# A decoder layer's first stage re-divided between ScalarE and VectorE, and the last output-projection unit moved into the delta stage

## The edit

In the first stage ScalarE normalizes tiles 0, 3 and 5 (as x times rstd plus a shift of minus mean times rstd, which VectorE computes as one column). Tile 1, the second memory tile, is normalized by VectorE in four column quarters. The first unit's high part is made in two halves, units 0 to 3 have their low parts made in four pieces each, and TensorE waits before each chunk of four (one k of the unit) where it waited for the whole unit. VectorE also weighs the first four memory columns' blocks. Statistics of tiles 2 to 5 stand later in VectorE's list. A load of x rows waits until the second memory tile has landed. The phase `mix_out` is dissolved: its instructions stand at the end of the lists of `delta_values`, and the last query units' loads wait there for the last outputs instead of for the phase.

```diff
@@ -309,6 +309,7 @@
         def sb(name, shape, dt=F32):
             return ctx.enter_context(self.nc.sbuf_tensor(name, shape, dt))
 
+        self.h1_t_at = -(-self.nc.sbuf_base // 32) * 32
         self.act_own = sb("act_own", [P, KD, PAD + OWN])
 
         place = -(-self.nc.sbuf_base // 32) * 32
@@ -429,8 +430,7 @@
         first, last = c < len(accs) // MB, c >= UNITS_MEM - len(accs) // MB
         for i in range(*part):
             k, cols = KQ * (c // 2) + i, slice(i * COLS, (i + 1) * COLS)
-            if i == 0:
-                self.wait_split(pe, c)
+            pe.wait_ge(self.s_lo, PIECES * ORDER[c] + i + 1)
             for n in range(MB):
                 tokens = slice(n * P, (n + 1) * P)
                 for term, (x, w) in enumerate(((hi, w_hi), (lo, w_hi), (hi, w_lo))):
@@ -536,6 +536,7 @@
     W_MEM, B_MEM, W_EMB, B_EMB = range(4)
     FIRST = KEY0
     CLEARED = 12
+    HALF = D // 2
     with phase(nc) as ctx:
         def sb(name, shape, dt=F32):
             return ctx.enter_context(nc.sbuf_tensor(name, shape, dt))
@@ -551,6 +552,10 @@
         s_filled, s_cut = sem("const_filled"), sem("const_cut")
         s_params, s_real, s_chain = sem("params_loaded"), sem("real_loaded"), sem("dve_chain")
         s_row, s_normed = [sem(f"rows_loaded{r}") for r in range(len(rows))], sem("rows_normed")
+        s_first_normed, s_mem_normed = sem("first_tile_normed"), sem("second_tile_normed")
+        s_first_hi, s_shift = sem("first_unit_half_high"), sem("tile_shifts")
+        SHIFTED = (0, 3, 5)
+        shift = sb("ln_shift", [P, len(SHIFTED)])
         s_mem_turned, s_mem_y, s_mem_hi, s_mem_lo = (sem("mem_" + n) for n in ("turned", "weighed", "high", "low"))
         s_turned, s_y, s_x_hi, s_x_lo = (sem("x_" + n) for n in ("turned", "weighed", "high", "low"))
         s_own, s_edges = sem("own_copied"), sem("edges_cleared")
@@ -596,6 +601,7 @@
             load_rows(1)
             sp.dma_start(params[:, :, :], dram["ln_columns"].rearrange("p (i k) -> p i k", i=4)).then_inc(s_params, 16)
             core.load_unit(sp, 0)
+            sp.wait_ge(s_row[1], 16)
             load_rows(2)
             core.load_unit(sp, 1)
             load_rows(3)
@@ -622,6 +628,7 @@
         def _(pe):
             def turn_mem(u):
 
+                pe.wait_ge(s_mem_normed, u // 2 + 1)
                 if u >= BANKS:
                     pe.wait_ge(s_mem_hi, 2 * (u - BANKS + 1))
                 for i in range(2):
@@ -640,9 +647,10 @@
 
             def project(c, part=(0, KQ)):
 
-                if part[0] == 0 and c % 2 == 0:
-                    pe.wait_ge(s_mem_lo, KQ * (c // 2 + 1))
-                core.project_memory(pe, accs, c, mem_hi, mem_lo, part)
+                for i in range(*part):
+                    if c % 2 == 0:
+                        pe.wait_ge(s_mem_lo, KQ * (c // 2) + i + 1)
+                    core.project_memory(pe, accs, c, mem_hi, mem_lo, (i, i + 1))
 
             def turn_memory_keys():
 
@@ -654,16 +662,19 @@
                     mm.then_inc(s_k_turned, 1)
 
             pe.wait_ge(s_cut, 6)
-            pe.wait_ge(s_normed, MB)
-            for u in range(MEM_PAIRS // 2):
+            pe.wait_ge(s_first_normed, 1)
+            turn_mem(0)
+            turn_mem(1)
+            project(0)
+            for u in range(2, MEM_PAIRS // 2):
                 turn_mem(u)
-            project(0)
+            project(1)
             for u in range(MEM_PAIRS // 2, MEM_PAIRS):
                 turn_mem(u)
-            for c in range(1, 4):
+            for c in range(2, 4):
                 project(c)
             pe.wait_ge(s_mem_hi, KD)
-            pe.wait_ge(s_normed, len(tiles))
+            pe.wait_ge(s_normed, TB)
             for c in (4, 5, 6):
                 for k in range(4 * (c - 4), 4 * (c - 3)):
                     turn(k)
@@ -685,6 +696,10 @@
                 if k >= RING:
                     act.wait_ge(s_mem_lo, k - RING + 1)
                 src = mem_bank(k // 2)[:, k % 2, :]
+                if k < KQ:
+                    act.wait_ge(s_mem_y, k + 1)
+                    act.activation(mem_hi[:, k, :], mem_y(k), ACT.Copy).then_inc(s_mem_hi, 1)
+                    return
                 act.activation(mem_y(k), src, ACT.Identity, scale=weight(W_MEM, k), bias=weight(B_MEM, k)).then_inc(s_mem_y, 1)
                 act.activation(mem_hi[:, k, :], src, ACT.Identity, scale=weight(W_MEM, k), bias=weight(B_MEM, k)).then_inc(s_mem_hi, 1)
 
@@ -709,18 +724,32 @@
                 act.wait_ge(s_k_turned, MH // 2)
                 act.activation(core.mk[:, 2 * pair:2 * pair + 2, :], k_bank(pair), ACT.Copy).then_inc(s_k_copied, 1)
 
+            def normalize_shifted(n, signal):
+                i = SHIFTED.index(n)
+                act.wait_ge(s_shift, i + 1)
+                act.activation(row(n), row(n), ACT.Identity, scale=ln.rstd[:, n, :], bias=shift[:, i:i + 1]).then_inc(signal, 1)
+
+            act.preload_act_table_set("exp_and_others")
+            normalize_shifted(0, s_first_normed)
+            hi, first = core.parts(0)[0], core.slot(0)
+            core.wait_loaded(act, 0)
+            act.activation(hi[:, 0:HALF], first[:, 0:HALF], ACT.Copy).then_inc(s_first_hi, 1)
+            mem_parts(0)
+            mem_parts(1)
+            act.activation(hi[:, HALF:D], first[:, HALF:D], ACT.Copy).then_inc(core.s_hi, 1)
+            mem_parts(2)
+            mem_parts(3)
+            core.split_hi(act, 1)
             act.wait_ge(s_params, 16)
-            core.split_hi(act, 0)
-            for k in range(4):
-                mem_parts(k)
-            core.split_hi(act, 1)
             for k in range(4, 12):
                 mem_parts(k)
             core.split_hi(act, 2)
+            normalize_shifted(3, s_normed)
             for k in range(12, KD):
                 mem_parts(k)
             for c in range(3, 5):
                 core.split_hi(act, c)
+            normalize_shifted(5, s_normed)
             for c in (5, 6, 7):
                 core.split_hi(act, c)
                 for k in range(4 * (c - 5), 4 * (c - 4)):
@@ -773,27 +802,61 @@
                 edge = core.act_own[:, :, 0:PAD]
                 dve.tensor_tensor(edge, edge, core.real_edge[:, CORES - 2:CORES - 1, :].to_broadcast([P, KD, PAD]), ALU.mult).then_inc(s_edges, 1)
 
+            def normalize_second(some):
+
+                dve.wait_ge(ln.s_rstd, 2)
+                for i in some:
+                    x = row(1)[:, i * COLS:(i + 1) * COLS]
+                    dve.tensor_scalar(x, x, ln.mean_var[:, 1, 0:1], ln.rstd[:, 1, :], ALU.subtract, ALU.mult).then_inc(s_mem_normed, 1)
+
+            def mem_weigh(some):
+
+                for k in some:
+                    dve.wait_ge(s_mem_turned, k // 2 + 1)
+                    dve.tensor_scalar(mem_y(k), mem_bank(k // 2)[:, k % 2, :], weight(W_MEM, k), weight(B_MEM, k), ALU.mult, ALU.add).then_inc(s_mem_y, 1)
+
+            def shift_of(n):
+
+                i = SHIFTED.index(n)
+                dve.wait_ge(ln.s_rstd, n + 1)
+                dve.scalar_tensor_tensor(out=shift[:, i:i + 1], in0=ln.mean_var[:, n, 0:1], scalar=-1.0, in1=ln.rstd[:, n, :],
+                                         op0=ALU.mult, op1=ALU.mult).then_inc(s_shift, 1)
+
             statistics(0)
+            shift_of(0)
             statistics(1)
-            normalize(0)
-            normalize(1)
-            core.split_lo(dve, 0)
-            mem_low(range(0, 4))
+            normalize_second(range(0, 2))
+            dve.wait_ge(s_first_hi, 1)
+            hi, lo = core.parts(0)
+            for i in range(2):
+                cols = slice(i * PIECE, (i + 1) * PIECE)
+                dve.tensor_tensor(lo[:, cols], core.slot(0)[:, cols], hi[:, cols].bitcast(F32), ALU.subtract).then_inc(core.s_lo, 1)
+            dve.wait_ge(s_params, 16)
+            mem_weigh(range(0, 2))
+            mem_low(range(0, 2))
+            dve.wait_ge(core.s_hi, 1)
+            for i in range(2, 4):
+                core.split_piece(dve, 0, i)
+            mem_weigh(range(2, 4))
+            mem_low(range(2, 4))
+            normalize_second(range(2, 4))
+            for i in range(PIECES):
+                core.split_piece(dve, 1, i)
             statistics(2)
-            mem_low(range(4, 6))
-            core.split_lo(dve, 1)
-            mem_low(range(6, 8))
+            mem_low(range(4, 8))
             normalize(2)
             statistics(3)
+            for i in range(PIECES):
+                core.split_piece(dve, 2, i)
+            shift_of(3)
             mem_low(range(8, 12))
-            normalize(3)
-            core.split_lo(dve, 2)
+            statistics(4)
             mem_low(range(12, KD))
-            statistics(4)
+            for i in range(PIECES):
+                core.split_piece(dve, 3, i)
             normalize(4)
-            core.split_lo(dve, 3)
             statistics(5)
-            normalize(5)
+            shift_of(5)
             core.split_lo(dve, 4)
```

(109 more changed lines are left out.)

## The computation

```python
def layer_norm(x, w, b):
    mu = mean(x); var = mean((x - mu) ** 2)
    return (x - mu) * rsqrt(var + 1e-5) * w + b

h = layer_norm(x, ln_emb_w, ln_emb_b)                 # x (512, 2048)
m = layer_norm(mem, ln_mem_w, ln_mem_b)               # mem (256, 2048)
mk, mv = split(m @ w_mem_kv)                          # w_mem_kv (2048, 1024)
o = concat([gated_delta_rule(h), stick_breaking_attention(h), memory_attention(h, mk, mv)])
h = layer_norm(ALPHA * h + o @ w_out, ln1_w, ln1_b)   # w_out (2048, 2048)
# product-key routing: 16 of 16384 experts for each token and head, rows of two tables gathered
h = layer_norm(ALPHA * h + peer_ffn(h), ln2_w, ln2_b)
```

## Baseline

| | |
|---|---|
| runs | 1034.64, 1051.60, 1038.09 us; median 1038.09 us |
| profiled execution | 1040.7 us; span of its slowest core 1038.9 us (cores 1017.4 to 1038.9 us) |
| busy share of the span | PE 76%, DVE 58%, ACT 24%, POOL 23% |
| DVE busy from 20 to 40 us | 4.74, 4.93, 4.93 and 4.77 us of each 5 us |
| 60 to 80 us | PE and ACT both busy 20 of 20 us |
| 700 to 1000 us (expert gathers) | DMA 0.99 busy at 336 GB/s; PE 131.5 us of 300 busy |
| granted TensorE clock, 25 to 30 us | 0.68 (1.00 from 30 to 35 us) |

### One profiled run, no edit

One profiled execution on the slowest core, in us unless ns is written; L12 is line 12 of the kernel. 1 busy time (PEld: TensorE's weight loads), 2 busy tenths in 40 slices (PEclk: granted clock), 3 DMA queues, 4 the chain that ended last, 5 costly groups with the idle time before them and its releaser, 6 DMA issues. The chain is left out here.

```text
span 1038.9 us, 10102 instructions; the slowest of 8 cores (1017.4 to 1038.9 us)
## 1 busy us (share of the span) xinstructions
PE 787.5 (76%) x3590; PEld 508.5 (49%) x3590; DVE 606.8 (58%) x1222; ACT 253.3 (24%) x562; POOL 240.5 (23%) x202
## 2 busy tenths in 40 slices
PE   2898999999899989999999989943444453535445
PEld 2685777777687756666755489710111010101111
DVE  5973466662455133555343448767676768586556
ACT  3585355544133212211121031101010101010000
POOL 1000111223232300000000017662424243343200
PEclk9899899999999999999998999977666666766767
DMA  9827566723412246353999949999999999999995
GB/s 279 278 93 219 190 198 223 198 96 119 166 41 81 61 163 238 132 211 133 299 330 331 333 189 320 322 344 336 338 331 336 338 336 338 333 333 346 331 359 192
DMA packets 55651, 255.36 MB, mean 246 GB/s; under 512 B 14224, under 2 KB 18608, under 8 KB 27056
## 3 DMA queue, kind: packets, MB, share of 16 engines
q0 software_dynamic: 18432, 134.23, 37.9%
q1 hardware_dynamic: 32992, 117.07, 33.5%
q10 hardware_dynamic: 4176, 3.41, 1.4%
HBM read 245.23 MB, written 9.45 MB: 245 GB/s over the span
## 5 line engine op out<-in xcount | busy, mean ns | idle before, releaser
L2369 PE MATMUL bank<-w_raw,mixes 128*64 128x512 f32 x144 | 92.4, 795 | 109.2 <-ACT mixes L2427 79.6
L421 PE MATMUL bank<-act_hi,w_hi 128*128 128x512 f32 x384 | 157.3, 410 | 0.9 <-PEq L253 0.9
L421 PE MATMUL bank<-act_lo,w_hi 128*128 128x512 f32 x384 | 153.1, 399 | 0.0
L421 PE MATMUL bank<-act_hi,w_lo 128*128 128x512 f32 x384 | 152.6, 397 | 0.0
L2369 PEld LDWEIGHTS bank<-w_raw,mixes 128*64 128x64 f32 x144 | 23.4, 177 | 177.0 <-ACT mixes L2427 91.4
L2524 DVE SCALAR_TENSOR_TENSOR act_hi_raw<-act_hi_raw,h 128x2048 f32<-128x2048 f32 x28 | 64.1, 2291 | 50.2 <-DMA act_hi_raw<-in_peer_u,expert 50.1
L421 PEld LDWEIGHTS bank<-act_hi,w_hi 128*128 128x128 f32 x384 | 73.2, 191 | 19.8 <-issue 5.0
L421 PEld LDWEIGHTS bank<-act_hi,w_lo 128*128 128x128 f32 x384 | 73.2, 191 | 16.2 <-issue 0.2
L421 PEld LDWEIGHTS bank<-act_lo,w_hi 128*128 128x128 f32 x384 | 73.3, 191 | 15.2 <-issue 1.0
L2369 PE MATMUL bank<-w_hi_raw,mixes 128*64 128x512 f32 x56 | 38.9, 846 | 51.5 <-ACT mixes L2427 37.1
L2588 POOL DMA_INDIRECT w_raw<-in_peer_v,expert x36 | 52.6, 1461 | 78.8 <-DVE acc L2540 43.6
(11 more groups left out here) (377 smaller groups left out, 1441.0 us busy)
## 6 DMA issues: line engine op xcount, KB each, us to landing
w_raw<-in_w_out SPq DMA_DIRECT2D x13, 1024.0 KB, 15.0
w_raw<-in_w_mem_kv SPq DMA_DIRECT2D x8, 1024.0 KB, 12.3
w_raw<-in_w_keys SPq DMA_DIRECT2D x8, 1024.0 KB, 10.9
w_raw<-in_w_queries SPq DMA_DIRECT2D x8, 1024.0 KB, 8.1
w_raw<-in_w_att SPq DMA_DIRECT2D x8, 1024.0 KB, 7.2
w_raw<-in_w_values SPq DMA_DIRECT2D x8, 1024.0 KB, 7.6
w_raw<-in_w_delta_queries SPq DMA_DIRECT2D x8, 1024.0 KB, 5.7
w_raw<-in_w_delta_gates SPq DMA_DIRECT2D x8, 1024.0 KB, 8.8
```

The lines of the kernel that those rows point to most:

```text
L421: mm = pe.matmul(out, w, x, start=(m == 0), stop=(m == SPLIT_MM - 1))
L2369: mm = pe.matmul(bank[0:OWN, 4 + d, :], mixes[:, e % RING, :], cols(V_PLACES[e % V_SLOTS][0], d), start=False, stop=(e == STEPS - 1))
```

## Measured

Slower: a run takes 2.1% more time than it did.

| | before | changed |
|---|---|---|
| median | 1035.83 us (5 executions, 1034.64 to 1051.6) | 1057.38 us (5 executions, 1055.66 to 1061.03) |
| ratio | | 1.0213, 95% interval 1.0189 to 1.0237 |
| profiled execution | 1040.7 us, cores 1017.4 to 1038.9 | 1056.3 us, cores 1022.7 to 1054.6 |
| TensorE's mean granted clock, by core | 0.877 to 0.892 | 0.881 to 0.891 on cores 0, 1, 4, 5; 0.856 to 0.862 on cores 2, 3, 6, 7 |

The loss is clear of the noise; the interval leaves open whether it is over 2%. The 21.5 us are not spread evenly: in the profiled execution the cores that kept their clock needed 1022.7 to 1035.4 us, inside the 1017.4 to 1038.9 us of the kernel before, and the four others 1043.9 to 1054.6 us.

A forecast was written before the change was run, and what follows sets the result against it. The first stage was taken as bound by VectorE, with TensorE and ScalarE full from 60 us; 1038 us less 1 us at x's start and 1 us at the seam gave 1036 us, range 1030 to 1042 us.

The forecast's parts named there:

- TensorE's first turn 1.5 us and its first product 4 us earlier: Start of the first stage: turning after a quarter of tile 1 brings first turn about 1.5 us, first product 4 us earlier.
- x starts 1 us earlier, 3 us either way: End of the first stage: VectorE sheds 4 us, takes on about 3.7 us, so x, at 55.35 us, starts 1 us earlier.
- The sizes on VectorE and ScalarE: First stage: VectorE about 95% busy from 20 to 40 us; weighings about 0.4 us each, ScalarE pass about 1.93 us.
- At the seam nearly all of 1 us goes: Seam: last output ready at 591.9 us, TensorE starts at 593.03 us; without the barrier nearly all of that, 1 us, goes.
- Nothing in these stages holds 21 us: Whole kernel: slower by over 2% would need 21 us, which nothing in these stages holds; chance 0.01.
- The risk named beside the forecast: First stage: tile 5 waits for later statistics and the ScalarE pass, x starts 3 to 4 us later, kernel about 1041 us.

## Looking back

### Why the prediction was wrong

**The main cause.** The changed kernel makes TensorE wait 5.15 us ahead of the third memory unit, and behind it pairs of cores are at a granted clock of 0.81 from about 48 us to about 209 us, where the kernel before has 0.96 to 1.00. This level makes some 17 of the 21.5 us. One edit takes wait, level and loss away: with ScalarE making the third unit's high part before it scales memory blocks 8 to 11, the wait was 1.48 us, no pair of cores was low in 12 executions (28 of 32 pairs in the changed kernel's eight on the same chip), and the kernel took 1037.42 us instead of 1060.03 us; the kernel before took 1037.75 us there. So it is shown that the place of that high part brings the level; that it does so through the wait is argued, from a run in which only idle products filled the wait (2 of 16 pairs low, but on a chip on which the changed kernel wasn't run). The Trainium skill (TensorE: Matmul & The Clock Gate, "Part 1: The HAM clock gate") tells of a peak-current limiter that takes a die to 13/16 of the clock (0.81) once three of its cores run dense matmuls. The level agrees with the 0.81 of the rows; here it came on pairs of cores, and in the profile of the kernel before eight cores ran dense matmuls from 60 to 200 us at 0.96 to 1.00, so the dense load alone didn't bring it.

**"TensorE's first turn 1.5 us and its first product 4 us earlier": right.** On the mean of the cores the first turn moved from 17.1 to 15.3 us and the first product from 22.6 to 18.6 us.

**"x starts 1 us earlier, 3 us either way": wrong, and the step that failed.** x, the part that keeps TensorE and ScalarE full, started at 59.0 us instead of 54.1 us on the mean of the cores, 4.8 us later (58.95 against 54.14 us). The prediction summed what VectorE sheds and takes on, and left out the order of TensorE's list, and with it the wait of VectorE for ScalarE. In that list the second unit's products had moved ahead of the turns of memory blocks 8 to 15. Before, those products (5.7 us) ran while ScalarE scaled blocks 8 to 11; now ScalarE got these blocks only behind the products, came to the third unit's high part at 37.11 us (34.96 us before, each on the slowest core), and VectorE waited 3.58 us and TensorE 5.15 us behind it. This order alone, put into the kernel before, gave a wait of 6.8 us and x 4.6 us later.

**The sizes on VectorE and ScalarE: fair.** VectorE was busy 97% of 20 to 40 us, not 95%. Four weighings took 0.50 us each (0.4 estimated), a low part in four pieces 2.50 us instead of 2.29 us (0.4 us more estimated, 0.21 us measured), and ScalarE's normalization 2.10 us, not the 1.93 us of its copies. By the Trainium skill (ScalarE: Activation LUTs, "What ACT_TABLE_LOAD costs") an instruction with constant scale and bias takes 186 ns and 0.833 ns for each element, and each operand read from a column 93 ns more; an estimate for 2048 elements is 1.89 us and, with two columns, 2.08 us. The trace agrees, with 1.92 and 2.10 us.

**"At the seam nearly all of 1 us goes": right.** The last output stood ready 1.12 us before TensorE started on it, and now 0.15 us; the gain of 0.97 us is read from the trace, and too small for the times to show.

**"Nothing in these stages holds 21 us": wrong.** The prediction took a microsecond late for a microsecond lost, at an unchanged clock; this is the step that makes the size of the miss. What was lost by lateness alone is 3 to 5 us: on pairs of cores that kept their clock the slower core took 1035.5 us against 1032.1 us on one chip and 1041.6 against 1037.4 us on another, and executions with the first wait filled, x late and no low pair took some 5 us more than the kernel before. The rest, some 17 of the 21.5 us, is the 0.81 level: in the same 120 us a core at 0.81 got through 497 matmuls, one at 1.00 through 582. The risk named beside the forecast was that tile 5 comes late, x starts 3 to 4 us later and the kernel takes 1041 us. TensorE did wait 1.1 to 1.6 us for that tile ahead of x, but most of the 4.8 us came from the wait ahead of the third unit (cut to 1.48 us, it gave 3.5 us back), and 1041 us put a price of 3 us on a loss of 21.5 us.

**What stays open.** A long wait isn't enough for the level: with TensorE's order alone in the kernel before, the wait was 6.8 us, every core fell to 0.50 and rose again, and 0 of 16 pairs were low. Nor, it seems, is lateness: with the first wait filled by 20 idle products and x as late as in the change, 2 of 16 pairs were low. (Both ran on a chip on which the changed kernel wasn't run.) With the first wait kept and only the second, 2.3 us ahead of the fourth unit, filled, 6 of 48 pairs were low; the change beside it had 8 of 20, and at least one in each execution. So it seems to take both stops.

Two falls of the clock by themselves are not enough: in the kernel before three cores were at 0.50 between 23 and 28 us and again between 47 and 52 us, with the first wait kept and the second filled five cores were there from about 38 to 46 us and again from about 58 to 65 us, and none of them went to 0.81. Against a simple rule stand also two traces of the changed kernel: in one a core fell to 0.81 about 1 us before its own second stop, when only its neighbour had stopped, and in another the level set in at 65 us. What in the chip answers to that was not found, nor why one chip showed it in 28 of 32 pairs and another in 8 of 20; the kernel before has pairs of as low a mean clock too, 20 of 164, of which none was traced.

### What to carry to other kernels

When a change moves work in one engine's list, write down for each engine what its next item waits for, and not only how much work an engine sheds: here a unit's products placed ahead of some transposes took away the cover of another engine's work, and one line placed earlier in ScalarE's list gave 22.6 us back. Look at the granted clock of every core, by stretch, before explaining a difference; a wait of a few microseconds can cost several times its length when the clock stays low behind it. A gain at the start of a stage is worth what reaches the stage's last input: 4 us ahead at the first product, at 18.6 us, had become 4.8 us behind at the start of x, at 59.0 us.

### What the runs showed of the hardware

A third level of TensorE's clock, 0.81, set in at 46 to 49 us on 18 cores of three profiled executions of the change and its first stage alone, on both cores of a pair within 0.3 us of each other, each by its own trace, and ended at 207.5 to 210 us, 158 to 162 us later. In between lay a stretch at 0.50, behind the second wait, and some 150 us of nearly unbroken matmuls (119.07 of 120 us busy from 80 to 200 us), which went on when the level ended. In a fourth execution the pair fell at 65 us and rose at 224 us, after 159 us. In these profiles it never came on one core of a pair alone; cores 0 and 1 kept 1.00 beside cores 2 and 3 at 0.81. Executions of the kernel before had pairs of as low a mean clock (20 of 164). A low pair's slower core needed about 20 us more than that of a pair beside it (1054.6 against 1035.4 us).
